# Products of a seven-product block multiplication that add up in one PSUM bank, in the feed-forward stage of a two-layer transformer step

## The chip, the cores and the metric

The kernel runs on one core of one Trainium2 chip. The metric is the device time of one execution in microseconds, the median over repeated runs. The core has five engines that work side by side, each through its own list of instructions in program order, and meet only at semaphores: TensorE (PE, matrix products, written to PSUM), VectorE (DVE), ScalarE (ACT), GpSimd (POOL) and SyncE (SP, which here issues the loads). PSUM has eight banks.

## The reference, cut to what matters

All data are float32. The program computes two layers over 640 tokens (512 sample and 128 prompt). The change touches the last part of each layer, the feed-forward network with 1024 model columns and 2816 hidden ones:

```python
h = rms_norm(x, norm2) * (1.0 + sc2) + sh2
a, u = split(h @ w_ffn_in[l], 2)                 # 1024 -> 2 x 2816
x = x + g2 * ((silu(a) * u) @ w_ffn_out[l])      # 2816 -> 1024
```

## The kernel before

**Split operands.** TensorE multiplies operands that are rounded, so every float32 operand is split into a high part (rounded, ACT, `Copy`) and a low part (operand minus high part, DVE), and each product is three matmuls: high by low, low by high, high by high.

**The stage.** `tail` (L2254) runs the last part of a layer as a list of slabs of weights (`tail_slabs`, L2108): four OUT slabs (output projection of attention), then the FFN in three groups of 8, 8 and 6 hidden tiles of 128, and after each group four BACK slabs, in which the group's result g = silu(a)*u goes through `w_ffn_out` and is added to x; in the first layer the first projections of the next layer follow. A slab of the FFN's input holds the 128 columns of a and the 128 columns of u of one hidden tile f, a "pair". The tiles f = 0 and 1 (IN) are multiplied plainly. The other twenty of a layer (SEVEN; 6, 8 and 6 in the three groups) use a block multiplication with seven products instead of eight: the slab's weights are cut into A11, A12 (columns of a, two halves of the 1024 rows) and A21, A22 (columns of u), the tokens into two halves of 320, and sums of weight blocks S1 to S4 and of token blocks are formed:

- S1 = A21 + A22, S2 = S1 - A11, S3 = A11 - A21, S4 = A12 - S2, formed by POOL in `weight_sums` (L2348);
- P1 = A11 by the first token block, P2 = A12, P3 = S4, P4 = A22, P5 = S1, P6 = S2, P7 = S3, each with its own token operand; a product is 12 matmuls of 128x128 by 128x320;
- a first half = P1 + P2; q = P1 + P6; r = q + P7; a second half = q + P5 + P3; u first half = r + P4; u second half = r + P5.

Before, each product has a PSUM bank of its own. The order on TensorE is P1, P2, P7, P5, P6, P3, P4 (`PRODUCT`, L2104). ACT copies P1 out of PSUM (`f_p`, L2454), DVE makes the other sums with one operation each (L2583 to L2600) and frees the banks, ACT runs silu over both halves of a (L2458), DVE multiplies (L2603), and g is split into `gH` (ACT, L2415) and `gL` (DVE, L2525).

**What sets the order.** `TailPlan` (L2156) writes out by hand which bank each product takes, who frees it, and the ring of weight blocks: the high and low parts of a block of 128x512 lie in one of eight ring slots, and block b may be written when the product that uses block b-8 is done. ACT (`highs`, L2379) and DVE (`lows`, L2483) go through the products' events in order, and at each make the parts of the block eight places on. A sum of weights is written by POOL into the low half of its block's slot, so POOL waits for that slot (`used`, L2279) before it starts a sum, and ACT waits for POOL's sum before it makes the high part. SP loads slab n once all blocks of slab n-2 have their low parts.

**The first pair of a layer** (f = 2) also waits for three sums of token blocks (t1, t2, t3; POOL L2339 and L2341, DVE L2546) and a fourth that replaces a quarter of h (POOL L2346); ACT and DVE split them (`t_high` L2440, `t_low` L2565, `hH` L2445, `hL` L2570).

**The group's end.** The first BACK slab (L2709) goes through its first column tile k by k, each k waiting for that hidden tile's `gL`; the second tile follows as a whole.

Of the kernel before, what the change touches and what calls it, by code (L numbers as in the profile page):

```python
# [118 lines left out]
class Stages:  # L119


    def __init__(self, nc, ctx):
# [107 lines left out]
        self.f_p, self.f_q, self.f_r, self.f_v = (at(f"f_{x}", [P, HALF], x0 + 51200 + 1280 * i) for i, x in enumerate("pqrv"))  # L230
# [1872 lines left out]
A11, A12, S3, S1, S2, S4, A22 = range(7)  # L2103
PRODUCT = ["P1", "P2", "P7", "P5", "P6", "P3", "P4"]  # L2104
FREED_BY_DVE = [None, 1, 3, 4, 2, 5, 6]
# [50 lines left out]
class TailPlan:  # L2156


    def __init__(self, slabs, norms):
        self.events, self.banks, self.waits, self.z = [], {}, {}, []  # L2160
        self.blocks, self.first, self.sums = [], [], {}
        self.at_load, per_slot = [], [0, 0]
        self.x_freed, self.freed = {}, {}
        ev = pair = freed = copied = ones = 0
        last = {}

        def take(key, banks, sem, count):
            self.banks[key] = banks
            self.waits[key] = [last[b] for b in banks if b in last]
            for b in banks:  # L2170
                last[b] = (sem, count)

        for n, slab in enumerate(slabs):
            kind, f0, nk, s = slab
            if n in norms:
                freed += 1
                take(("norm", norms[n]), [2 * pair % 8, 2 * pair % 8 + 1], "tile_freed", freed)
# [3 lines left out]
            self.first.append(len(self.blocks))  # L2181
            tiles = {SEVEN: 7, ROWS: TT, COLS: 1 if s == 4 else 2}.get(kind, 2)
            self.events.append(list(range(ev, ev + tiles)))
            ev += tiles
            if kind == SEVEN:
                ones += 1
                self.freed[n] = freed
                for j in range(7):
                    sem, count = ("tile_freed", freed + FREED_BY_DVE[j]) if j else ("p1_copied", ones)
                    take((n, j), [(2 * pair + j) % 8], sem, count)  # L2190
                freed, pair = freed + 6, pair + 4
                for j in range(7):
                    self.blocks.append((n, j, 0, self.events[n][j]))
                self.sums[n] = 4 * len(self.sums)
            elif kind == ROWS:
                if s % 2 == 0:
                    self.row_pair, pair = pair, pair + 3
                for c in range(TT):
                    key, bank = (n, c), (2 * self.row_pair + c) % 8
                    if s % 2 == 0:  # L2200
                        self.banks[key], self.waits[key] = [bank], [last[bank]] if bank in last else []
# [3 lines left out]
                self.blocks += [(n, k, 0, self.events[n][-1]) for k in range(4)]  # L2205
            else:
                for c in range(tiles):
                    if kind == IN:
                        sem, count = "tile_freed", freed + 2
                    elif kind == COLS:  # L2210
                        copied += 1
                        sem, count = "tile_copied", copied
                    else:
                        freed += 1
                        sem, count = "tile_freed", freed
                        self.x_freed[n, c] = freed
                    take((n, c), [2 * pair % 8, 2 * pair % 8 + 1], sem, count)
                    pair += 1
                if kind == IN:
                    freed += 2  # L2220
                if n in norms:
                    self.blocks += [(n, c, h, self.events[n][-1]) for h in range(2) for c in range(tiles)]
                else:
                    self.blocks += [(n, c, h, self.events[n][c]) for c in range(tiles) for h in range(2)]
# [3 lines left out]
            for u in z_after(slab):  # L2228
                copied += 1
                take(("z", u), [2 * pair % 8, 2 * pair % 8 + 1], "tile_copied", copied)  # L2230
                self.z[n].append((u, ev, copied, pair % 4))
                pair, ev = pair + 1, ev + 1
        self.ready_at = {}
        for b in range(4, len(self.blocks)):
            self.ready_at.setdefault(self.blocks[b - 8][3] if b >= 8 else -1, []).append(b)
# [8 lines left out]
    def index(self, n, c, half):  # L2244

        return next(b for b in range(self.first[n], len(self.blocks)) if self.blocks[b][:3] == (n, c, half))

    def freed_at(self, n, j):


        return self.freed[n] + FREED_BY_DVE[j]


def tail(nc, m, d, L):  # L2254
# [19 lines left out]

    def n_x(j, k):
# [7 lines left out]
    def block_source(b):  # L2283


        n, c, half, _ = plan.blocks[b]
        slab = slabs[n]
        if slab[0] != SEVEN:
            return block_raw(m, n, slab, c, half), None
        if c in (A11, A12, A22):  # L2290
            return block_raw(m, n, slab, int(c == A22), int(c != A11)), None
        return ring_block(m.ring_sum, b, 4), plan.sums[n] + {S3: 1, S1: 2, S2: 3, S4: 4}[c]

    with m.block() as block:
        @block.sync
        def _(sp):
            for j in range(2):
                sp.sem_inc(m.sem(f"slab_loaded{j}"), 16)
            for n in range(2, N):
                sp.wait_ge(m.sem("w_low"), plan.first[n - 1])  # L2300
                load_tail_slab(sp, m, d, L + (slabs[n][0] in (COLS, ROWS)), n, slabs[n], m.sem(f"slab_loaded{n % 2}"))
                if more and n == N - 4:
                    sp.wait_ge(m.sem("tile_done"), plan.events[N - 7][-1] + 1)
# [5 lines left out]
        def _(pool):  # L2309
# [21 lines left out]
            def token_sums():  # L2331


                b11, b12 = m.n_x0[:, :, 0:HALF], m.n_x0[:, :, HALF:T]
                b21, b22 = m.n_x1[:, :, 0:HALF], m.n_x1[:, :, HALF:T]
                t1, t2 = m.t_sum[:, 0, :, :], m.t_sum[:, 1, :, :]
                done = m.sem("t_summed")
                pool.wait_ge(m.sem("sums_done"), 1)
# [484 lines left out]
```

## Time and profile before

| | |
|---|---|
| median of the runs | 2596.45 us (3 runs, 2596.27 to 2596.54) |
| the profiled execution | 2598.4 us, of which the span from the first to the last instruction 2596.6 us |
| TensorE busy in the span | 2417.8 us (93%), 16718 matmuls |
| VectorE busy | 1403.9 us (54%) |
| ScalarE busy | 943.9 us (36%) |
| GpSimd busy | 476.3 us (18%) |
| mean granted TensorE clock | 0.962 of full speed |

A line of the profile names the line of the kernel, the engine, the operation, and what it writes and reads; behind it stand the busy time, and the idle time of that engine just ahead with what ended it. TensorE's matmuls overlap: one is shown as lasting 0.31 us while the next starts 0.147 us after it.

### The profile page before, as it was taken

The page shows a single profiled execution, that of the slowest core. Times are in us where ns is not written, and L with a number is a line of the kernel's source. Part 1 is how long each engine was busy: PE and PEld are TensorE (multiplying, and loading weights), DVE is VectorE, ACT ScalarE, POOL GpSimd, SP SyncE. Part 2 cuts the span into 40 slices and gives each one's busy share as a digit, 9 for nine tenths or more (in the row PEclk, how much of TensorE's full clock was granted, in tenths as well). Part 3 has the DMA queues.
Part 4 walks back from the last instruction along what each step waited for, and adds up shares of the span by engine and source line. Part 5 has one row for each costly group of instructions (what it writes and reads, how often), then busy time and mean ns, then how long its engine had stood idle before and what let it go on. Part 6 is the DMA issues. An engine that isn't in the chain of part 4 may idle for free. (4 is left out here: it accounts for less than half of the span.)

```text
span 2596.6 us, 40454 instructions
## 1 busy us (share of the span) xinstructions
PE 2417.8 (93%) x16718; PEld 2240.6 (86%) x16718; DVE 1403.9 (54%) x2040; ACT 943.9 (36%) x1747; POOL 476.3 (18%) x345
## 2 busy tenths in 40 slices
PE   6988989999998899999999799898999889999997
PEld 5767867799998899999998688677999889999997
DVE  4334657642225784865753446676222458658383
ACT  3433346631122442333335233675111234324241
POOL 1231000000002530413234010000000045133130
PEclk8989999999999999999989899999999999999999
DMA  7233233222222122232220531311222212323221
GB/s 216 90 120 116 66 98 124 74 73 74 74 82 67 45 84 67 82 98 66 82 90 17 171 98 38 124 37 37 79 81 74 70 45 66 97 66 96 68 71 68
DMA packets 246198, 213.52 MB, mean 82 GB/s; under 512 B 8929, under 2 KB 231713, under 8 KB 246017
## 3 DMA queue, kind: packets, MB, share of 16 engines
q1 hardware_dynamic: 239696, 208.10, 26.0%
q10 hardware_dynamic: 5808, 2.17, 0.4%
q8 instruction: 134, 2.20, 0.4%
q0 software_dynamic: 512, 0.66, 0.3%
q14 instruction: 48, 0.39, 0.0%
HBM read 206.46 MB, written 4.46 MB: 81 GB/s over the span
## 5 line engine op out<-in xcount | busy, mean ns | idle before, releaser
L2493 DVE TENSOR_TENSOR ring_low<-raw,ring_high 128x512 fp32r<-128x512 f32 (+1 forms) x282 | 270.9, 984 | 95.3 <-ACT ring_high L2390 95.1
L2390 ACT ACTIVATE ring_high<-raw 128x512 fp32r<-128x512 f32 (+1 forms) x282 | 159.1, 609 | 268.0 <-PE ps L2634 249.5
L1533 DVE TENSOR_TENSOR wL<-raw,wH 128x1024 fp32r<-128x1024 f32 (+1 forms) x46 | 79.8, 1736 | 287.4 <-ACT wH L1474 286.7
L2682 PE MATMUL ps<-hH,ring_low 128*128 128x320 f32 x640 | 199.8, 312 | 4.8 <-issue 4.8
L2682 PE MATMUL ps<-hL,ring_high 128*128 128x320 f32 x640 | 199.5, 312 | 0.0
L2682 PE MATMUL ps<-hH,ring_high 128*128 128x320 f32 x640 | 199.4, 311 | 0.0
L332 PE MATMUL ps<-wH,hL 128*128 128x512 f32 (+1 forms) x460 | 176.1, 383 | 14.7 <-DVEq L998 14.7
L1640 DVE SCALAR_TENSOR_TENSOR xT<-ps,mod,xT 128x512 f32<-128x512 f32 (+1 forms) x128 | 64.6, 546 | 225.7 <-PE ps L2634 225.7
L2634 PE MATMUL ps<-gH,ring_low 128*128 128x320 f32 x704 | 164.1, 315 | 19.0 <-DVE gL L2525 19.0
L369 PE MATMUL ps<-hH,wL 128*128 128x320 f32 x768 | 178.1, 314 | 0.0
L369 PE MATMUL ps<-hL,wH 128*128 128x320 f32 x768 | 176.3, 311 | 0.0
L369 PE MATMUL ps<-hH,wH 128*128 128x320 f32 x768 | 176.2, 311 | 0.0
L332 PE MATMUL ps<-wH,hH 128*128 128x512 f32 (+1 forms) x460 | 173.0, 376 | 0.0
L2634 PE MATMUL ps<-gL,ring_high 128*128 128x320 f32 x704 | 163.1, 314 | 0.0
L2634 PE MATMUL ps<-gH,ring_high 128*128 128x320 f32 x704 | 162.9, 313 | 0.0
L2682 PE MATMUL ps<-t_high,ring_low 128*128 128x320 f32 x480 | 149.4, 311 | 8.4 <-DVE f_r L2589 5.8
L332 PE MATMUL ps<-wL,hH 128*128 128x512 f32 (+1 forms) x400 | 149.6, 374 | 0.0
L2682 PE MATMUL ps<-t_low,ring_high 128*128 128x320 f32 x480 | 148.6, 310 | 0.0
L2682 PE MATMUL ps<-t_high,ring_high 128*128 128x320 f32 x480 | 148.6, 310 | 0.0
L2493 DVE TENSOR_TENSOR ring_low<-ring_sum,ring_high 128x512 fp32r<-128x512 f32 x160 | 120.9, 786 | 50.6 <-POOL ring_sum L2361 28.9
L2634 PE MATMUL ps<-hH,ring_low 128*128 128x320 f32 x464 | 111.6, 323 | 29.9 <-DVEq L2531 16.5
L2356 POOL TENSOR_TENSOR ring_sum<-raw 128x512 f32<-128x512 f32 x40 | 55.6, 1390 | 450.3 <-PE ps L2634 248.5
(320 smaller groups left out, 6107.4 us busy)
## 6 DMA issues: line engine op xcount, KB each, us to landing
raw<-in_w_in SPq DMA_DIRECT2D x56, 1024.0 KB, 5.3
raw<-in_w_ffn_in SPq DMA_DIRECT2D x88, 512.0 KB, 5.0
modw<-in_w_mod SPq DMA_DIRECT2D x24, 1024.0 KB, 5.2
gmod<-in_w_mod SPq DMA_DIRECT2D x16, 1024.0 KB, 7.5
raw<-in_w_ffn_out SPq DMA_DIRECT2D x16, 1024.0 KB, 5.1
raw<-in_w_branch SPq DMA_DIRECT2D x24, 512.0 KB, 3.4
head_w<-in_w_mod SPq DMA_DIRECT2D x8, 1024.0 KB, 12.0
raw<-in_w_out SPq DMA_DIRECT2D x8, 1024.0 KB, 5.2
```

The lines of the kernel that those rows point to most:

```text
L332: last = nc.tensor.matmul(m.ps[:, bank, 0:cols], tok(a[:, k0 + k, :], tt), w[:, k, :], start=(k0 + k == 0 and q == 0), stop=(k0 + k == KT ...
L369: last = nc.tensor.matmul(m.ps[:, 2 * pair + n, 0:HALF], w[:, k, col:col + P], a[:, k0 + k, n * HALF:(n + 1) * HALF], start=(k == 0 and q ...
L1533: nc.vector.tensor_tensor(m.wL[:, slot, 0:n], m.raw[:, slot, 0:n], m.wH[:, slot, 0:n].bitcast(F32), ALU.subtract).then_inc(m.sem("low_read ...
L1640: ins = nc.vector.scalar_tensor_tensor(out=seg, in0=src[c], scalar=g, in1=seg, op0=ALU.mult, op1=ALU.add)
L2356: nc.gpsimd.tensor_tensor(s3, a11, a21, ALU.subtract).then_inc(done, 1)
L2390: nc.scalar.activation(ring_block(m.ring_high, b, src.shape[1], src.shape[2]), src, ACT.Copy).then_inc(m.sem("w_high"), 1)
L2493: nc.vector.tensor_tensor(ring_block(m.ring_low, b, nk, cols), src, ring_block(m.ring_high, b, nk, cols).bitcast(F32), ALU.subtract).then_ ...
L2634: last = nc.tensor.matmul(m.ps[:, bank + h, 0:HALF], w[:, kk, :], a[:, k, h * HALF:(h + 1) * HALF], start=(k == 0 and q == 0), stop=(k == ...
L2682: last = nc.tensor.matmul(m.ps[:, plan.banks[n, i][0], 0:HALF], w[:, k, :], a[:, k, :], start=(k == 0 and q == 0), stop=(k == 3 and q == 2))
```

## The change

- The seven products of a pair take three banks of the two pairs of banks that it had. P1, P6, P7 and P4 add up in one bank, in this order: after P1, ACT copies the bank (that is P1), after P6 again (q = P1 + P6), after P7 again (r = q + P7); after P4 the bank is the first half of u, and DVE multiplies from it. P5 and P3 add up in another, P2 stands alone.
- The order on TensorE is P1 of pair n, P4 and P3 of pair n-1, then P2, P6, P5, P7 of pair n. After a group's last pair P4 and P3 run inside the first BACK slab, between its k-tiles 1 and 2.
- TensorE waits ahead of P6 for the copy of P1, ahead of P7 for that of P6, ahead of P4 for that of P7, and ahead of P3 until DVE has added r to P5's bank.
- The first BACK slab goes by k, both column tiles at each k.
- Silu and the multiply run on halves of 320 tokens.
- POOL forms S1 first, then S2 (into two buffers of its own, `f_s2`), then S3 and S4. It starts S1 when the slot of S1's block is free.
- SP waits for the low part of the last block of slab n-2, which is now that of S4.
- DVE makes the token sums t1 and t3, POOL t2 and the fourth.

The core of the diff. The plan, and POOL's sums of weights:

```diff
-PRODUCT = ["P1", "P2", "P7", "P5", "P6", "P3", "P4"]
-FREED_BY_DVE = [None, 1, 3, 4, 2, 5, 6]
+FACTOR = {"P1": A11, "P2": A12, "P3": S4, "P4": A22, "P5": S1, "P6": S2, "P7": S3}
+BANK = {"P1": 0, "P6": 0, "P7": 0, "P4": 0, "P2": 1, "P5": 2, "P3": 2}
...
+                take((n, 0), [(2 * pair + j) % 8 for j in range(3)])
+                here = [(n, "P1")] + ([] if begins else [(n - 1, "P4"), (n - 1, "P3")]) + \
+                    [(n, p) for p in ("P2", "P6", "P5", "P7")]
+                for x, p in here:
+                    block(x, FACTOR[p], 0, (x, p))
...
             def weight_sums(n):
                 pool.wait_ge(m.sem(f"slab_loaded{n % 2}"), plan.at_load[n])
-                pool.wait_ge(*used(b + S3))
+                pool.wait_ge(*used(b1))
+                nc.gpsimd.tensor_tensor(s1, a21, a22, ALU.add).then_inc(done, 1)
+                pool.wait_ge(done, 4 * i + 1)
+                if i >= 2:
+                    pool.wait_ge(m.sem("w_low"), plan.index(seven[i - 2], S2) + 1)
+                nc.gpsimd.tensor_tensor(s2, s1, a11, ALU.subtract).then_inc(done, 1)
+                pool.wait_ge(*used(b3))
                 nc.gpsimd.tensor_tensor(s3, a11, a21, ALU.subtract).then_inc(done, 1)
```

ACT, the copy out of the shared bank and the order of its work in a slab:

```diff
+            def copy_bank(n, what):
+                f, to = f_of[n], {"P1": m.f_p[:, :], "P6": m.f_q[:, f_of[n] % 2, :], "P7": m.f_r[:, :]}[what]
+                act.wait_ge(m.sem("tile_done"), plan.event[n, what] + 1)
...
+                nc.scalar.activation(to, m.ps[:, plan.banks[n, 0][0], 0:HALF], ACT.Copy
...
                 elif kind == SEVEN:
+                    for (x, what), event in events.items():
+                        if what in ("P1", "P6", "P7"):
+                            copy_bank(x, what)
+                        elif what == "P3":
+                            silu_half(x, 1)
+                        elif what == "P2":
+                            silu_half(x, 0)
+                        if what == "P6" and (n - 1, "P3") in events:
+                            g_high(n - 1)
                         highs(event)
```

DVE, the order of its work in a slab:

```diff
                 elif kind == SEVEN:
+                    for (x, what), event in events.items():
+                        if what == "P4":
+                            multiply_first(x)
+                        elif what == "P3":
+                            add_a(x, 1)
+                        elif what == "P2":
+                            add_a(x, 0)
+                            if (n - 1, "P3") in events:
+                                multiply_second(n - 1)
+                        elif what == "P7":
+                            add_u(x)
+                        if what == "P5" and (n - 1, "P3") in events:
+                            g_low(n - 1)
                         lows(event)
```

TensorE, the waits ahead of a product and the first BACK slab:

```diff
+            def product(n, what):
+                if what == "P6":
+                    pe.wait_ge(m.sem("p_copied"), f - 1)
+                elif what == "P7":
+                    pe.wait_ge(m.sem("q_copied"), f - 1)
+                elif what == "P4":
+                    pe.wait_ge(m.sem("r_copied"), f - 1)
+                elif what == "P3":
+                    pe.wait_ge(m.sem("u_summed"), f - 1)
...
+                elif kind == BACK and s == 0:
+                    for k in range(nk):
+                        if k == 2:
+                            product(n - 1, "P4")
+                            product(n - 1, "P3")
+                        pe.wait_ge(m.sem("g_low"), f_of[n - nk + k] + 1)
+                        for c in range(2):
+                            last = half_tile(n, c, 2 * k // nk, m.gH, m.gL, [k % (nk // 2)])
```

## Rows read from the trace of the kernel before

**Rows 1.** The page's busy times: us (share of the span), instructions.
```profile
PE 2417.8 (93%) x16718; PEld 2240.6 (86%) x16718; DVE 1403.9 (54%) x2040; ACT 943.9 (36%) x1747; POOL 476.3 (18%) x345
```

**Rows 2.** Groups of TensorE's instructions: count, busy us, mean ns, idle before, releasers.
```profile
L2682 PE MATMUL ps<-hH,ring_low 128*128 128x320 f32 x640 | 199.8, 312 | 4.8 <-issue 4.8
...
L2634 PE MATMUL ps<-gH,ring_low 128*128 128x320 f32 x704 | 164.1, 315 | 19.0 <-DVE gL L2525 19.0
...
L2682 PE MATMUL ps<-t_high,ring_low 128*128 128x320 f32 x480 | 149.4, 311 | 8.4 <-DVE f_r L2589 5.8 <-DVE ring_low L2493 2.6
```

**Rows 3.** Timeline of TensorE, first three pairs of layer 0: start us, duration us.
```profile
893.86 0.31 PE L2682 MATMUL ps<-hH,ring_low 128*128 128x320 f32 x1
...
911.89 0.31 PE L2682 MATMUL ps<-hH,ring_low 128*128 128x320 f32 x1
...
927.72 0.31 PE L2682 MATMUL ps<-t_high,ring_low 128*128 128x320 f32 x1
```

**Rows 4.** Timeline of TensorE, gaps: shortest and longest of seven, and the long one.
```profile
1279.07 0.90 PE L2634 MATMUL ps<-gH,ring_low 128*128 128x320 f32 x2 [4.12 <-DVE gL L2525]
...
2170.25 0.39 PE L2682 MATMUL ps<-hH,ring_low 128*128 128x320 f32 x1 [2.40 <-issue]
...
2541.35 0.56 PE L2634 MATMUL ps<-gH,ring_low 128*128 128x320 f32 x2 [3.21 <-DVE gL L2525]
```

**Rows 5.** Stretches behind gaps: from:to, length, TensorE busy (matmuls), granted clock, DMA, GB/s.
```profile
908.56:911.89 3.33, 3.33 (x13) 0.50 0.32 79
983.86:987.11 3.25, 3.25 (x12) 0.52 0.92 316
1145.22:1148.50 3.28, 3.28 (x22) 1.00 0.96 313
1279.07:1284.00 4.93, 4.93 (x19) 0.51 0.49 154
2171.36:2174.79 3.43, 3.43 (x16) 0.50 0.00 1
2245.44:2250.01 4.57, 4.57 (x20) 0.63 0.72 229
2406.87:2410.23 3.36, 3.36 (x12) 0.50 0.95 308
```

**Rows 6.** Timeline of POOL: a token sum, and sums of weight blocks.
```profile
877.83 3.42 POOL L2339 TENSOR_TENSOR t_sum<-n_x 128x1280 f32<-128x1280 f32 x1
...
917.40 1.75 POOL L2358 TENSOR_TENSOR ring_sum<-raw 128x512 f32<-128x512 f32 x1
919.30 1.57 POOL L2361 TENSOR_TENSOR ring_sum<-ring_sum,raw 128x512 f32<-128x512 f32 x1
...
928.03 1.30 POOL L2356 TENSOR_TENSOR ring_sum<-raw 128x512 f32<-128x512 f32 x1 [5.33 <-PE ps L2682]
```

**Rows 7.** Groups of POOL's instructions, FFN of layer 0 (870 to 1320 us).
```profile
L2358 POOL TENSOR_TENSOR ring_sum<-raw 128x512 f32<-128x512 f32 x20 | 28.6, 1432 | 6.3 <-PE ps L2682 6.0
...
L2361 POOL TENSOR_TENSOR ring_sum<-ring_sum,raw 128x512 f32<-128x512 f32 x20 | 27.9, 1393 | 15.2 <-PE ps L2634 8.8 <-PE ps L2682 5.8
```

**Rows 8.** Timeline of ACT, from the last plain tile to the second pair.
```profile
889.82 0.63 ACT L2390 ACTIVATE ring_high<-ring_sum 128x512 fp32r<-128x512 f32 x1 [8.62 <-POOL ring_sum L2356]
...
895.73 0.68 ACT L2432 ACTIVATE f_a<-ps 128x640 f32<-128x640 f32 x1
...
903.19 0.42 ACT L2454 ACTIVATE f_p<-ps 128x320 f32<-128x320 f32 x1
...
918.99 0.62 ACT L2390 ACTIVATE ring_high<-raw 128x512 fp32r<-128x512 f32 x1
919.51 1.14 ACT L2390 ACTIVATE ring_high<-ring_sum 128x512 fp32r<-128x512 f32 x2
920.98 0.63 ACT L2390 ACTIVATE ring_high<-ring_sum 128x512 fp32r<-128x512 f32 x1 [0.32 <-POOL ring_sum L2361]
```

**Rows 9.** Timeline of DVE beside POOL's second sum.
```profile
916.60 1.40 DVE L2603 TENSOR_TENSOR f_u<-f_a,f_u 128x640 f32<-128x640 f32 x1
```

More of the change, by code:

```diff
@@ L2180, in __init__ @@
             self.at_load.append(per_slot[n % 2])
[L2181 to L2184, printed above, removed]
+            tiles = {ROWS: TT, COLS: 1 if s == 4 else 2}.get(kind, 2)
             if kind == SEVEN:
[L2186 to L2194, printed above, removed]
+                take((n, 0), [(2 * pair + j) % 8 for j in range(3)])
+                pair += 2
+                here = [(n, "P1")] + ([] if begins else [(n - 1, "P4"), (n - 1, "P3")]) + \
+                    [(n, p) for p in ("P2", "P6", "P5", "P7")]
+                for x, p in here:
+                    block(x, FACTOR[p], 0, (x, p))
+                if not begins:
+                    freed += 2
+                    self.freed[n - 1, "P4"], self.freed[n - 1, "P3"] = freed - 1, freed
+                    b = self.banks[n - 1, 0]
+                    last[b[0]], last[b[2]] = ("tile_freed", freed - 1), ("tile_freed", freed)
+                freed += 1
+                self.freed[n, "P2"] = freed
+                last[self.banks[n, 0][1]] = ("tile_freed", freed)
             elif kind == ROWS:
@@ L2200, in __init__ @@
                     if s % 2 == 0:
-                        self.banks[key], self.waits[key] = [bank], [last[bank]] if bank in last else []
+                        take(key, [bank])
                     else:
@@ L2217, in __init__ @@
[L2217 to L2222, printed above, removed]
-                else:
-                    self.blocks += [(n, c, h, self.events[n][c]) for c in range(tiles) for h in range(2)]
+                        free((n, c), "tile_copied", copied)
+                    elif kind == IN:
+                        free((n, c), "tile_freed", freed + 2)
+                    else:
+                        free((n, c), "tile_freed", freed + c + 1)
+                        self.x_freed[n, c] = freed + c + 1
@@ new lines, in __init__ @@
+                freed += 0 if kind == COLS else 2
+                if ends:
+                    b = self.banks[n - 1, 0]
+                    last[b[0]], last[b[2]] = ("tile_freed", freed - 3), ("tile_freed", freed - 2)
+                if n in norms or ends:
+                    for h in range(2):
+                        for c in range(tiles):
+                            block(n, c, h, (n, tiles - 1))
+                        if ends and h == 0:
+                            for p in ("P4", "P3"):
+                                block(n - 1, FACTOR[p], 0, (n - 1, p))
+                else:
+                    for c in range(tiles):
+                        for h in range(2):
+                            block(n, c, h, (n, c))
@@ L2229, in __init__ @@
                 copied += 1
-                take(("z", u), [2 * pair % 8, 2 * pair % 8 + 1], "tile_copied", copied)
+                take(("z", u), [2 * pair % 8, 2 * pair % 8 + 1])
+                free(("z", u), "tile_copied", copied)
                 self.z[n].append((u, ev, copied, pair % 4))
                 pair, ev = pair + 1, ev + 1
+        at = {key: e for events in self.events for key, e in events.items()}
+        self.blocks = [(n, what, half, at[key]) for n, what, half, key in self.blocks]
+        self.event = at
         self.ready_at = {}
+        ready = -1
         for b in range(4, len(self.blocks)):
-            self.ready_at.setdefault(self.blocks[b - 8][3] if b >= 8 else -1, []).append(b)
+            ready = max(ready, self.blocks[b - 8][3]) if b >= 8 else -1
+            self.ready_at.setdefault(ready, []).append(b)
     def pair(self, key):
@@ L2242, in next_blocks, with index @@
         return self.ready_at.get(event, ())
[L2244 to L2251, printed above, removed]
+    def index(self, n, what, half=0):
+        return next(b for b in range(self.first_block[n], self.last_block[n] + 1) if self.blocks[b][:3] == (n, what, half))
 def tail(nc, m, d, L):
@@ L2273, in tail @@
             count += 1
+    seven = [n for n in range(N) if slabs[n][0] == SEVEN]
     def n_x(j, k):
@@ L2708, in _ @@
                         for half in range(2):
[L2709 to L2714 removed]
+                            last = half_tile(n, c, half, aH, aL)
                         last.then_inc(m.sem("tile_done"), 1)
```

330 lines of the change are left out of this document (178 added, 152 removed).

## The prediction, made before the changed kernel was run

> **What bounds the kernel now.** First the page's busy times: TensorE works 2417.8 of 2596.6 us [rows 1], so an edit that doesn't shorten TensorE's work can win only idle time there, and loses what idle time it adds. Then TensorE's groups of instructions with the idle time ahead of each [rows 2]. In the FFN the idle time is small and named: 19.0 us ahead of the output projection, ended by gL (six group ends, two layers); 5.8 us ended by f_r, in eight gaps; 2.6 us ended by ring_low; 4.8 us marked "issue". The last two stand at the first pair of a layer (f = 2), where the token sums are still being made. Then the timeline of a steady pair [rows 3]: from 911.89 to 927.72 stand 108 matmuls without a gap, 0.1466 us each, so a product of 12 takes 1.76 us and a pair of seven 12.32. Pairs inside a group already run with TensorE full: nothing can be won there. Last, what a gap does to the clock. Seven gaps of 2.40 to 3.21 us stand in the two FFNs, and one of 4.12 [rows 4]. After five of the seven, and after the long one, the granted clock is near 0.5 for a stretch (the 1.2 GHz level); after the gap ahead of 1145.22 it stays at 1.00 (2.4 GHz) [rows 5], and so after the one of 3.21, where the first two matmuls last 0.56 us together and not 0.90 as at 1279.07 [rows 4]. The extra time is a stretch's length less its matmuls at 0.147: 1.42 (908.56), 1.49, 1.08, 1.63 and 1.60 us, together 7.2 over seven gaps, 1.03 a gap; after the long gap 2.14.
>
> **What the change removes.** (1) Group ends. P4 and P3 of the last pair go between k-tiles 1 and 2 of the first output slab, and that slab needs the last gL only at its last k-tile: five k-tiles of 12 matmuls (8.8 us) later, or three (5.3 us) in the group of six. The chain to be covered is an add, half a silu, a multiply, gH and gL, each under 1 us. So the 19.0 go, with 6 x 0.16 (an idle time is counted from a matmul's modelled end, 0.31 after its start, a pitch is 0.147) and the slow stretches behind them, 1.49 + 1.63 + 1.60 + 2.14 = 6.9: **26.9 us**. (2) The f_r gaps go, as P6 no longer waits for a bank that DVE frees: 8 x (5.8 / 8 + 0.16) = **7.1 us**. (3) First pair of a layer. Now 2.6 + 4.8 idle, 4 x 0.16 and slow stretches of 1.42 + 1.08: 10.5 us for both layers. Afterwards P4, which waited for hL, stands a slab later; but P6 moves from fifth to third place and must wait until ACT has copied P1. That copy stands at 903.19, behind the three t_high and hH [rows 8], and ends at 903.6; P6 could start at 893.86 + 3.52 = 897.38 [rows 3]. So 6.2 us would be the wait with ACT as it is; POOL gives a 3.42 us token sum to DVE [rows 6], which brings this forward by about as much: I take 3.0, with a slow stretch of 1.03, or 8.1 for both layers, and win **2.4** (bounds -5 and +10). Sum of gains 36 us, from 29 to 44.
>
> **What costs nothing.** DVE does five operations on half tiles instead of eight; it doesn't set TensorE's pace. Two more ACT copies (0.42 each) and a second silu call add some 1 us to a pair's ACT work, which delays nothing by itself. The matmuls are the same in number and size; whether a product opens a bank or adds to it changes nothing that the trace could price, as eleven of each twelve add already. SP loads slab n once the low part of S4 of pair n-2 is made (now: of A22 of that pair), and has, as now, most of a pair's 12 us until ACT takes the slab's first block; what waits behind it on SP are later loads only.
>
> **What it adds: a wait in ACT's queue, each pair.** P1, P6, P7 and P4 now share a bank, so P7 must not start until ACT has copied P6, and only P5 (1.76 us) stands between. ACT works in program order. At the event P2 of pair n it runs silu of a half and then the high part of the block eight places on. The order is P1, P4', P3', P2, P6, P5, P7, seven a slab, so eight on from P2(n) is P6(n+1): its factor S2(n+1), which ACT needs from POOL. POOL makes S2 after S1, S1 goes into the ring slot of P5(n+1), and that slot is free when the block eight before, P6(n), has been used. So ACT stands at the high part of S2(n+1) until P6(n) has ended and POOL has made two sums; behind it in ACT's queue is the copy of P6(n), and for that copy P7(n) waits on TensorE. Before, the same queue also stood still for POOL: at 889.82 ACT had waited 8.62 us for a sum, and the silu of f = 1, whose tile was done at 893.86 - 7.04 = 886.8, ran at 895.73 [rows 3, 8]. It cost nothing, since TensorE then waited for no copy of ACT's. That cover is gone.
>
> From the start of P5(n), at full clock:
> - POOL sees P6's end 0.31 after the next product began (927.72 to 928.03) [rows 3, 6].
> - S1 1.43 and S2 1.39, the means of the add and of the dependent subtract [rows 7], with 0.15 between them (917.40 + 1.75 to 919.30) [rows 6].
> - ACT starts 0.11 after POOL's end (919.30 + 1.57 to 920.98) [rows 6, 8].
> - The next ACT instruction follows a high part by 0.52 (918.99 to 919.51), and a copy of 128x320 out of PSUM takes 0.42 [rows 8].
> - The release of TensorE by ACT has no row in the FFN; the nearest is the 0.11 just named; I take 0.10.
>
> Together 4.43, less the 1.76 of P5: **2.67 us a pair**. Ends: with 1.30 a sum (928.03) and 0.05 at the release 2.40; with 1.75 for each, the high part's whole 0.62 and 0.15 at the release 3.50. I take 2.67, since the means of twenty sums are nearer to it than the single rows at the ends.
>
> It happens in each pair that has another pair behind it in its group (after the last pair of a group the eighth block on is a plain one of w_ffn_out): 5 + 7 + 5 a layer, **34** in all, 34 x 2.67 = 91 us. Such a gap is in the trace's range of 2.40 to 3.21 (it will be shown some 0.16 shorter), so I charge it the 1.03 of clock per gap: 35 us. Bounds: no slow stretch, and the longest (1.63) after each. In all 34 x 3.70 = **126 us lost**.
>
> The rest of the ring has slack in this period of 15 us. Counting from P1(n): ACT has done silu of P2's half by about 10.0, while S2 comes at about 12.0, so DVE's add ahead of that silu may be 2 us late. DVE then stands at the low part of S2 behind ACT's; queued behind it are two more low parts, gL and the add of P5's bank. P3(n-1), due at 3.5, needs that add of the pair before, done by about 2.1. P6's own need of P1's copy (2.5) is due at 7.0.
>
> One thing in the trace bears on the 1.43 and 1.39. A sum lasts 1.30 at 928.03 but 1.75 at 917.40 [rows 6], where DVE had begun a multiply of two SBUF tiles at 916.60; that multiply lasted 1.40 [rows 9]. The Trainium skill, page "SBUF — State Buffer", section "Who interferes with whom", has it that a DVE instruction with two SBUF inputs and a GpSimd one that reads SBUF take a shared read port in turn, the second waiting for the whole of the first; the rows agree in kind. By that rule S1 would be free (DVE's add reads PSUM) and S2 held behind DVE's half multiply, an estimate of 2.75 a pair instead of 2.67, or 3 us in all. Nothing above or below rests on it.
>
> **Sum.** Lost 126, won 36: +90 us on the profiled execution of 2598.4 us (a span of 2596.6 and 1.8 around it). The median of the runs shown is 2596.45, 0.08% below; I put the 90 on the median: **2686 us**.
>
> **Rivals.**
> - *The stalls without the clock.* Seven gaps are few, and two kept 1.00. Then 34 x 2.67 - 36 = +55: 2651. Against it: five of seven. Chance 0.25. With a slow stretch after each (7.2 / 5 = 1.44) it would be 34 x 4.11 - 36 = +104: 2700, at the other end of the same case.
> - *Faster: the sum is there in time.* Place: ACT's wait for S2(n+1). If POOL had S2 ready when ACT comes to it at about 10.0, P6's copy would end at 10.5 or so and P7 start on time at 10.56. That decides from S1 beginning 2 us before P6's end. For it: S2 has two buffers of its own, and POOL is idle for most of a pair (5.33 us ahead of 928.03) [rows 6]. Against it: S1 is written into a slot that P6(n) still reads, and POOL waits for P6's count. Price nothing, and the gains stand alone: 2596.45 - 36 = 2560. Chance 0.10.
> - *The gains and a small stall.* If POOL's two sums and ACT's two steps took 2.76 us instead of 4.43, the stall would be 1 us and, if gaps so short leave the clock alone, 34 - 36: no change, 2595. No pair of sums in the rows is that short. Chance 0.03.
>
> **Numbers.** Forecast (stalls and the clock) 0.62, stalls without the clock 0.25, faster 0.10, no change 0.03. The range takes the bounds: 34 x 2.40 - 42 = +40 at the low end, 34 x (2.67 + 1.63) - 29 = +117, and with a stall nearer 3 us some +130 at the high end: 2636 to 2726. It leaves out the last two cases. A measurement of this kernel tells about 0.2% (5 us) from no change: faster 0.10, within 0.03, slower 0.87.
>
> **What would show it.** In the timeline of a pair inside a group: a gap of about 2.5 us on TensorE ahead of P7, ended by ACT's copy into f_q; ACT idle ahead of it, ended by POOL's S2; P5 and P6 back to back. 34 such gaps and none in a group's last pair. Granted clock near 0.5 after most of them. No gap ended by gL at the group ends and none by f_r; ahead of the first pair's P6 a wait of some 3 us. The prediction is wrong if POOL's S2 ends before ACT has finished its silu, if P7 follows P5 without a gap, or if the group ends still wait for gL.

## The result, and the profile after

The changed kernel takes 2681.8 us, the median of four runs (2679.88 to 2683.55), against 2596.49 us for the kernel before: a ratio of 1.0324 (95% interval 1.0306 to 1.0342), **85 us slower**. The forecast was 2686. The profiled execution took 2679.88 us, with a span of 2678.0.

First the page's busy times of the changed kernel, to be laid beside [rows 1]:

```profile
PE 2442.7 (91%) x16718; PEld 2261.7 (84%) x16718; DVE 1303.4 (49%) x1922; ACT 984.6 (37%) x1867; POOL 455.6 (17%) x343
```

The number of matmuls is the same, yet TensorE is busy 24.9 us longer: matmuls that ran at the lower clock, as the rows below show. VectorE has 100 us less work; that this gained any time is not shown.

Then TensorE's groups of the changed kernel (count, busy us, mean ns, idle before, what ended it), the three that answer to [rows 2]:

```profile
L2781 PE MATMUL ps<-t_high,ring_low 128*128 128x320 f32 x480 | 158.0, 329 | 86.7 <-ACT f_q L2470 80.0 <-DVE ring_low L2556 6.7
...
L2781 PE MATMUL ps<-hH,ring_low 128*128 128x320 f32 x640 | 206.7, 323 | 0.0
...
L2730 PE MATMUL ps<-gH,ring_low 128*128 128x320 f32 x704 | 160.4, 309 | 0.0
```

The gains are there: the 19.0 us ended by gL are 0.0, the 5.8 us ended by f_r are gone. The loss has one name, f_q: 80.0 us ended by ACT's copy of P6. In the timeline these are 34 gaps of 2.23 to 2.71 us, mean 2.35, one in each pair that has another pair behind it in its group, and none in a group's last pair.

Where the time goes is read in the timeline of the changed kernel (start us, duration us; in brackets the idle time ahead and what ended it). The first rows are the first pair of layer 0 and a multiply that ran beside no sum, the rest one steady pair:

```profile
875.48 4.21 POOL L2379 TENSOR_TENSOR t_sum<-n_x,t_sum 128x1280 f32<-128x1280 f32 x1
879.78 3.29 POOL L2384 TENSOR_TENSOR n_x<-n_x,t_sum 128x1280 f32<-128x1280 f32 x1
...
897.95 0.42 ACT L2470 ACTIVATE f_p<-ps 128x320 f32<-128x320 f32 x1
...
898.51 0.39 PE L2781 MATMUL ps<-t_high,ring_low 128*128 128x320 f32 x1 [3.32 <-DVE ring_low L2556]
...
979.98 0.49 DVE L2633 TENSOR_TENSOR f_u<-f_a,f_u 128x320 f32<-128x320 f32 x1 [0.21 <-DVE f_a L2606]
...
1094.43 0.31 PE L2781 MATMUL ps<-t_high,ring_low 128*128 128x320 f32 x1
...
1096.19 0.31 PE L2781 MATMUL ps<-t_high,ring_low 128*128 128x320 f32 x1
...
1096.50 1.28 POOL L2396 TENSOR_TENSOR ring_sum<-raw 128x512 f32<-128x512 f32 x1 [4.05 <-DVE ring_low L2556]
...
1097.02 1.11 DVE L2633 TENSOR_TENSOR f_u<-f_a,f_u 128x320 f32<-128x320 f32 x1 [0.21 <-DVE f_a L2606]
...
1097.86 1.39 POOL L2400 TENSOR_TENSOR f_s<-ring_sum,raw 128x512 f32<-128x512 f32 x1
...
1099.37 0.63 ACT L2431 ACTIVATE ring_high<-f_s 128x512 fp32r<-128x512 f32 x1 [2.00 <-POOL f_s L2400]
1099.90 0.42 ACT L2470 ACTIVATE f_q<-ps 128x320 f32<-128x320 f32 x1
...
1100.47 0.39 PE L2781 MATMUL ps<-t_high,ring_low 128*128 128x320 f32 x1 [2.35 <-ACT f_q L2470]
```

P6 runs from 1094.43, P5 from 1096.19. At 1096.50, once P6 is done, POOL starts S1, at 1097.86 S2. ACT has stood idle for 2.00 us when it gets S2 at 1099.37; only then does it copy P6, whose values had lain in PSUM since before 1096.50, and P7 starts at 1100.47. By the pitch it was due at 1096.19 + 1.76 = 1097.95.

From one such gap to the next pass either 14.92 us or 16.45, where seven products take 12.32: the stall itself is 2.60 us, and 1.53 more pass where a slow stretch follows. The stretches view of the changed kernel (length, then busy time with count of PE, PEld, DVE, ACT, POOL, granted clock, DMA share, GB/s) has a pair of each kind, and the slow stretch of the first:

```profile
1100.47:1116.91 16.44, 14.08 (x84) 13.84 (x85) 8.79 (x14) 6.62 (x14) 5.20 (x5) 0.90 0.24 65
1116.91:1131.82 14.91, 12.55 (x84) 12.32 (x85) 8.78 (x14) 6.63 (x14) 5.20 (x5) 1.00 0.26 71
1101.86:1105.29 3.43, 3.43 (x15) 3.43 (x14) 2.68 (x5) 1.08 (x3) 0.00 (x0) 0.50 0.00 0
```

All engines do the same work in both pairs; only the granted clock differs, 0.50 (the 1.2 GHz level) between 1101.86 and 1105.29. Such a stretch stands behind 22 of the 34 gaps. So the change lost 34 x 2.60 + 22 x 1.53 = 88 + 34 = 122 us, and what is left, 122 - 85 = 37 us, it won.

### The profile page after: what moved, and what is told of

The parts are those of the page before. It is cut to its first block and busy times, and to the rows that moved or that the text cites. A ratio compares the mean times of both kernels' runs of the same rounds, so it can differ in the third digit from the quotient of the medians.

```text
span 2678.0 us, 40486 instructions
## 1 busy us (share of the span) xinstructions
PE 2442.7 (91%) x16718; PEld 2261.7 (84%) x16718; DVE 1303.4 (49%) x1922; ACT 984.6 (37%) x1867; POOL 455.6 (17%) x343
## 5 line engine op out<-in xcount | busy, mean ns | idle before, releaser
L2556 DVE TENSOR_TENSOR ring_low<-raw,ring_high 128x512 fp32r<-128x512 f32 (+1 forms) x282 | 225.7, 826 | 137.0 <-ACT ring_high L2431 136.0
L2781 PE MATMUL ps<-t_high,ring_low 128*128 128x320 f32 x480 | 158.0, 329 | 86.7 <-ACT f_q L2470 80.0
L2781 PE MATMUL ps<-hH,ring_low 128*128 128x320 f32 x640 | 206.7, 323 | 0.0
L2781 PE MATMUL ps<-hL,ring_high 128*128 128x320 f32 x640 | 205.2, 321 | 0.0
L2781 PEld LDWEIGHTS ps<-t_high,ring_low 128*128 128x128 f32 x480 | 94.9, 198 | 95.1 <-issue 88.0
L2730 PE MATMUL ps<-gL,ring_high 128*128 128x320 f32 x704 | 160.4, 309 | 0.0
L2730 PE MATMUL ps<-gH,ring_high 128*128 128x320 f32 x704 | 160.4, 309 | 0.0
L2730 PE MATMUL ps<-gH,ring_low 128*128 128x320 f32 x704 | 160.4, 309 | 0.0
L2781 PE MATMUL ps<-t_high,ring_high 128*128 128x320 f32 x480 | 157.2, 327 | 0.0
L2781 PE MATMUL ps<-t_low,ring_high 128*128 128x320 f32 x480 | 156.3, 326 | 0.0
L2730 PE MATMUL ps<-hH,ring_low 128*128 128x320 f32 x464 | 110.9, 321 | 30.3 <-DVEq L2636 16.5
L1503 ACT ACTIVATE gate<-ps 128x640 f32<-128x640 f32 x48 | 33.6, 705 | 269.6 <-PE ps L371 269.6
```

Of the source, the lines that this page charges most:

```text
L1503: nc.scalar.activation(halves(m.gate[:, c, :]), m.ps[:, 2 * c:2 * c + 2, 0:HALF], ACT.Sigmoid).then_inc(m.sem("gates_ready"), 1)
L2556: nc.vector.tensor_tensor(ring_block(m.ring_low, b, nk, cols), src, ring_block(m.ring_high, b, nk, cols).bitcast(F32), ALU.subtract).then_ ...
L2730: last = nc.tensor.matmul(m.ps[:, bank + h, 0:HALF], w[:, kk, :], a[:, k, h * HALF:(h + 1) * HALF], start=(k == 0 and q == 0), stop=(k == ...
L2781: last = nc.tensor.matmul(m.ps[:, plan.banks[n, 0][BANK[what]], 0:HALF], w[:, k, :], a[:, k, :], start=(first and k == 0 and q == 0), stop ...
```

## Experiments

**Is it the place of the copy in ACT's queue?** The theory: P7 waits because the copy of P6 stands behind S2's high part, so moving it ahead removes the gap with nothing else touched. The rival: something else (the bank, DVE, POOL) would hold P7 as long. Run `e1_copy_first`, in ACT's loop:

```diff
                         elif what == "P2":
                             silu_half(x, 0)
+                            continue
+                        if what == "P6":
+                            highs(events[n, "P2"])
```

> Edit: in ACT's order alone, the copy of P6 is put ahead of the high part of S2(n+1); DVE, POOL and TensorE as in the changed kernel. Theory (P7 waits because P6's copy stands behind S2's high part in ACT's queue): the 34 gaps of 2.36 us ahead of P7 go. S2 still reaches ACT 3.19 us after P5's start, and behind it stand g's high part, two more high parts and now the copy of P7, which ends some 6.1 us after P5's start; P4, due at 5.28, waits 0.8 us for it. 34 such gaps ended by f_r, too short for a slow stretch: 2596.5 - 36 + 34 x 0.8 = 2588 us (2570 to 2600). Rival (the shared bank itself costs the time: a copy and a release between two products of one bank): P7 still waits, the time stays near 2682.

Measured: 2584.28 us, ratio 0.9953 (0.9938 to 0.9968). TensorE's groups of this kernel:

```profile
L2784 PE MATMUL ps<-hH,ring_low 128*128 128x320 f32 x640 | 200.1, 313 | 12.1 <-ACT f_r L2470 12.1
...
L2784 PE MATMUL ps<-t_high,ring_low 128*128 128x320 f32 x480 | 152.6, 318 | 6.8 <-DVE ring_low L2559 6.7 <-ACT f_q L2470 0.2
```

The 80.0 us ended by f_q are 0.2. This move of one ACT instruction is worth 97 us, and puts the kernel below the one before. A wait of the same kind is left one product later: the copy of P7 now stands behind S2's high part, and 28 gaps of 0.43 us are ended by f_r, where 34 of 0.8 were expected. The next run, `e2_copies_first_both`, moves the high parts made at P2, P6 and P5 (and their low parts on DVE) behind all of the pair's copies:

```diff
+                        if what in ("P2", "P6", "P5"):
+                            continue
+                        if what == "P7":
+                            for p in ("P2", "P6", "P5"):
+                                highs(events[n, p])
                         highs(event)
```

> Edit: on ACT the high parts of the events P2, P6 and P5 are made after the copy of P7, on DVE their low parts after the add of P5's bank; nothing else. Theory: no copy and no add that TensorE waits for stands behind POOL's sums any more; no gap ahead of P7, P4 or P3, TensorE full inside the groups as before the change, and the change's gains stand alone: 2596.5 - 36 = 2560 us (2552 to 2570). Rival (shared bank): P7, P4 and P3 wait as long as a copy or an add takes after the product, time above 2600.

Measured: 2564.1 us, ratio 0.9875 (0.986 to 0.989). Its groups:

```profile
L2791 PE MATMUL ps<-hH,ring_low 128*128 128x320 f32 x640 | 197.8, 309 | 0.0
...
L2791 PE MATMUL ps<-t_high,ring_low 128*128 128x320 f32 x480 | 153.1, 319 | 6.8 <-DVE ring_low L2561 3.3 <-ACT f_p L2470 3.3
```

No gap is left inside a group; what remains, 6.8 us, is the first pair of each layer. Inside a group neither the shared bank nor the order of the products costs anything by itself.

**Is it POOL's sums after P6's end?** The other end of the same chain: leave ACT's order alone and have S2 earlier. S2 = (A21 - A11) + A22 can be made without S1, in two operations into its own buffer, before the ring slot is free. Run `e3_s2_early` does so; `e4_one_sum` leaves only its last operation behind P6's end; `e5_s1_twice` makes S1 twice, so that three sums stand there. The edits on POOL, in this order:

```diff
+                nc.gpsimd.tensor_tensor(s2, a21, a11, ALU.subtract).then_inc(m.sem("s2_begun"), 1)
+                pool.wait_ge(m.sem("s2_begun"), i + 1)
+                nc.gpsimd.tensor_tensor(s2, s2, a22, ALU.add).then_inc(done, 1)
                 pool.wait_ge(*used(b1))
                 nc.gpsimd.tensor_tensor(s1, a21, a22, ALU.add).then_inc(done, 1)
...
-                nc.gpsimd.tensor_tensor(s2, s1, a11, ALU.subtract).then_inc(done, 1)
```

```diff
-                pool.wait_ge(*used(b1))
-                nc.gpsimd.tensor_tensor(s1, a21, a22, ALU.add).then_inc(done, 1)
...
-                nc.gpsimd.tensor_tensor(s2, s1, a11, ALU.subtract).then_inc(done, 1)
+                nc.gpsimd.tensor_tensor(s2, a21, a11, ALU.subtract).then_inc(m.sem("s2_begun"), 1)
+                pool.wait_ge(m.sem("s2_begun"), i + 1)
+                pool.wait_ge(*used(b1))
+                nc.gpsimd.tensor_tensor(s2, s2, a22, ALU.add).then_inc(done, 1)
+                nc.gpsimd.tensor_tensor(s1, a21, a22, ALU.add).then_inc(done, 1)
```

```diff
                 pool.wait_ge(*used(b1))
+                nc.gpsimd.tensor_tensor(s1, a21, a22, ALU.add).then_inc(m.sem("s1_twice"), 1)
+                pool.wait_ge(m.sem("s1_twice"), i + 1)
                 nc.gpsimd.tensor_tensor(s1, a21, a22, ALU.add).then_inc(done, 1)
```

> Edit: on POOL alone, S2 is formed in its own buffer with two operations (A21 - A11, then + A22) ahead of S1, so it waits for no ring slot; five sums a pair instead of four; ACT's order as in the changed kernel. Theory: S2 is there when ACT comes to it, 1.2 us after P5's start; then 0.53 for the high part, 0.42 for the copy and 0.14 to the release, 2.3 us against 1.76 of P5: a gap of about 0.35 as the profile shows it (0.5 lost a pair), no slow stretch behind it, 2596.5 - 36 + 17 = 2578 us (2562 to 2600). Rival (ACT's own work, not POOL's sum, holds the copy): the gap stays at 2.36 and the time at 2682.

> Edit: on POOL alone, the first of S2's two operations (A21 - A11) is made early, the second (+ A22) waits for the end of P6 as S1 does in the changed kernel, and S1 comes behind it: one sum instead of two between P6's end and ACT's high part. Theory: the gap ahead of P7 is shorter by one sum (1.36 us), about 1.0 shown and 1.2 lost a pair. Clock: in the two traces gaps of 1.2 to 1.3 us brought no slow stretch, so none is expected here: 2596.5 - 36 + 34 x 1.2 = 2601 us (2590 to 2610). Rival on the clock (each gap brings a slow stretch as often as one of 2.36 does, 22 in 34, 1.53 us each): 2635 us.

> Edit: the changed kernel with S1 formed twice by POOL, so that three sums lie between P6's end and ACT's high part of S2. Theory: the gap ahead of P7 grows by one sum and its hand-over, 1.36 us, to 3.7 as shown; 34 x 1.36 = 46 us: 2728 us if slow stretches come as often as in the changed kernel (22 of 34), up to 2748 if behind each. Rival (the 2.36 us come from something else than POOL's sums, which would hide a third): 2682 us.

Measured: no sum behind P6's end 2582.61 us (0.9945, 0.9931 to 0.996), one 2602.98 (1.0024, 1.0014 to 1.0033), two (the change) 2681.8, three 2759.44 (1.063, 1.0614 to 1.0646). One group each, of `e3_s2_early`, `e4_one_sum` and `e5_s1_twice`:

```profile
L2782 PE MATMUL ps<-t_high,ring_low 128*128 128x320 f32 x480 | 152.4, 317 | 20.9 <-ACT f_p L2471 11.5 <-ACT f_q L2471 9.4
```
```profile
L2782 PE MATMUL ps<-t_high,ring_low 128*128 128x320 f32 x480 | 152.6, 318 | 42.3 <-ACT f_q L2471 30.8 <-DVE ring_low L2557 5.8 <-ACT f_p L2471 5.7
```
```profile
L2783 PE MATMUL ps<-t_high,ring_low 128*128 128x320 f32 x480 | 172.2, 359 | 133.1 <-ACT f_q L2472 123.8 <-ACT f_p L2472 9.2
```

The idle time ended by f_q is 9.4, 30.8, 80.0 and 123.8 us: each sum behind P6's end adds to it. The third adds 1.34 us to the gap of a steady pair (2.36 to 3.70), one sum of 1.28 and 0.07 to the next. That is the chain of the prediction, shown from its other end. (The first pair of a layer waits longer ahead of P6 in these kernels: 5.7 us in the first two and 4.6 in the third, instead of 3.3. In all three traces POOL makes one sum more before ACT goes on to the token operands; in the first two DVE's three `t_low` also take 6.46 us together instead of 5.40, while POOL makes sums for the next pair. No run separates the two.)

The *times* of these runs don't go by the stall alone. Steady pairs of `e4_one_sum`, then of `e5_s1_twice`, in the stretches view with the columns as above:

```profile
921.21:934.66 13.45, 12.55 (x84) 12.32 (x85) 8.85 (x14) 6.63 (x14) 7.03 (x6) 1.00 0.29 78
```
```profile
909.26:928.26 19.00, 15.31 (x84) 15.07 (x85) 8.13 (x13) 6.00 (x13) 6.45 (x6) 0.84 0.20 56
928.26:946.05 17.79, 14.09 (x84) 13.85 (x85) 8.97 (x14) 6.63 (x14) 6.47 (x6) 0.90 0.22 60
```

With one sum the pair is 1.13 us over 12.32 (27 of 28 pitches between such gaps lie between 13.44 and 13.46), and the clock stays at 1.00: the rival of 2635 in its expectation, where the gaps are charged for the clock, is out. With three the stall is 2.60 + 1.34 = 3.94 us, and what the pairs (mean 18.29 us) have beyond 12.32 + 3.94 is 2.0 us of clock in each, where the change has 33.7 / 34 = 1.0. The expectation of 2728 to 2748 missed by 11 us, since the price of a gap isn't a constant.

**Do the group ends need only the order by k-tile?** Run `e6_ktile_alone` puts into the kernel before nothing but the first output slab by k, both column tiles at each k:

```diff
+                elif kind == BACK and s == 0:
+                    for c in range(2):
+                        wait_free((n, c))
+                    for k in range(nk):
+                        pe.wait_ge(m.sem("g_low"), f_of[n - nk + k] + 1)
+                        for c in range(2):
+                            last = half_tile(n, c, 2 * k // nk, m.gH, m.gL, [k % (nk // 2)])
...
-                            if kind == BACK and s == 0 and c == 0:
-                                for kk in range(nk // 2):
-                                    pe.wait_ge(m.sem("g_low"), f_of[n - nk + half * nk // 2 + kk] + 1)
-                                    last = half_tile(n, c, half, aH, aL, [kk])
```

> Edit: the kernel before with one part of the change, the first output slab of a group by k-tile (both column tiles at each k, gL awaited k by k); products, banks and queues as before. Theory: the last gL is needed at the slab's last k-tile only, 12 us (or 9) after the slab's start, so the six gaps ended by gL (19.0 us) and the slow stretches behind them (6.9) go, and with 6 x 0.16 the time falls by 26.9: 2596.5 - 27 = 2570 us (2565 to 2576). The f_r gaps (5.8) stay. Rival (the group's end needs P4 and P3 inside the slab): some of the gaps stay, 2580 or more.

Measured: 2596.48 us, ratio 1.0 (0.9991 to 1.001). The expectation missed by 26 us. The group of the output slabs and the timeline at the first group's end:

```profile
L2634 PE MATMUL ps<-gH,ring_low 128*128 128x320 f32 x704 | 163.2, 314 | 19.9 <-DVE f_u L2593 19.9
```
```profile
971.01 0.31 PE L2682 MATMUL ps<-hH,ring_high 128*128 128x320 f32 x1
...
974.04 0.48 DVE L2593 TENSOR_TENSOR f_u<-f_r,ps 128x320 f32<-128x320 f32 x1
...
974.88 0.87 PE L2634 MATMUL ps<-gH,ring_low 128*128 128x320 f32 x2 [3.56 <-DVE f_u L2593]
```

The gaps ended by gL (19.0 us) are gone, and 19.9 us ended by f_u stand in their place. Going by k, the second column tile starts at once, and its banks still hold P7 and P5 of the last pair until DVE has added them. In the change a pair has only three banks, and the second tile's are none of the last pair's: nothing waits for them, the 0.0 at L2730 above. So the gain of 27 us isn't the k order's alone; whether the new banks would give it without that order was not tried.

**The first pair of a layer.** Ahead of P6 of f = 2 the changed kernel waits 3.32 and 3.33 us. The profile puts this down to DVE's ring_low, but the copy of P1 ends at 897.95 + 0.42 = 898.37 and P6 starts 0.14 later, as P7 starts 0.15 after the copy of P6 in the steady pair. Run `e7_first_pair` tests it: to `e2_copies_first_both` it adds that copy ahead of gH and hH, and moves the silu of the first half behind the copy of P6.

```diff
                     highs(events[n, 1])
+                    if f == 1:
+                        copy_bank(n + 1, "P1")
                     g_high(n)
...
-                        elif what == "P2":
+                        if what == "P6":
                             silu_half(x, 0)
```

> Edit: the kernel with ACT's copies ahead of POOL's sums (the second experiment), and for the first pair of a layer ACT's copy of P1 ahead of gH and of the high part of hH; the copy of P6 ahead of silu. Theory on the first pair's wait (3.33 us ahead of P6, which in one layer the profile puts down to ACT's copy f_p and in the other to DVE's ring_low): it is ACT's copy of P1 in both, so both gaps go, with the slow stretches behind them: 2564 - 2 x (3.3 + 0.16 + 1.5 to 2.6) = 2553 us (2548 to 2558). Rival (DVE's low parts hold P6): the gaps stay at 3.3 and the time at 2564.

Measured: 2561.6 us, ratio 0.9872 (0.9855 to 0.9888). A miss by 9 us, though the wait tested is gone. Its groups, then its timeline:

```profile
L2793 PE MATMUL ps<-hH,ring_low 128*128 128x320 f32 x640 | 198.6, 310 | 6.4 <-ACT f_r L2470 6.4
...
L2793 PE MATMUL ps<-t_high,ring_low 128*128 128x320 f32 x480 | 148.5, 309 | 0.6 <-DVE t_low L2687 0.6
```
```profile
904.96 0.48 DVE L2613 TENSOR_TENSOR f_a<-f_p,ps 128x320 f32<-128x320 f32 x1
905.53 0.47 ACT L2457 ACTIVATE f_a<-f_a 128x320 f32<-128x320 f32 x1 [6.17 <-DVEq L2616]
905.90 0.42 ACT L2470 ACTIVATE f_r<-ps 128x320 f32<-128x320 f32 x1
...
906.47 0.38 PE L2793 MATMUL ps<-hH,ring_low 128*128 128x320 f32 x1 [3.21 <-ACT f_r L2470]
```

P6 now waits 0.3 us, so it was ACT's copy of P1 and not DVE. But the same fault came back one product on: the copy of P7 stands behind the silu, ACT waits 6.17 us there for DVE's add, and P4 of the first pair starts 3.21 us late. `e8_silu_last` puts the silu behind the copy of P7 too:

```diff
-                        if what == "P6":
-                            silu_half(x, 0)
                         if what == "P6" and (n - 1, "P3") in events:
                             g_high(n - 1)
...
                         if what == "P7":
+                            silu_half(x, 0)
                             for p in ("P2", "P6", "P5"):
```

> The kernel e7_first_pair with one more move in ACT's queue: the silu of the first half of a now follows the copy of P7 instead of the copy of P6. Theory: the 3.21 us ahead of P4 in the first pair of each layer came from the copy of P7 standing behind that silu, which waits for DVE's add. Then the gaps ended by f_r go (2 x 3.2, and up to 2 x 1.0 of slow clock behind them): 2561.6 - 6.4 to 8.4 = 2553 to 2555 us, no gap over 1 us left in the first pairs, none inside the groups. Rival: the copy of P7 waits for something else in the first pair (token sums, DVE), then the wait stays or turns up ahead of the next product, and the time stays at 2560 to 2562.

Measured: **2554.91 us**, ratio 0.9841 (0.9826 to 0.9856), within the 2553 to 2555 of the theory; the rival of 2560 to 2562 is out. Its groups:

```profile
L2792 PE MATMUL ps<-hH,ring_low 128*128 128x320 f32 x640 | 197.9, 309 | 2.6 <-issue 2.6
...
L2792 PE MATMUL ps<-t_high,ring_low 128*128 128x320 f32 x480 | 148.7, 310 | 0.9 <-DVE t_low L2686 0.6
```

One detail of the expectation missed: a gap of 1.28 us remains in each layer's first pair. The profile calls it "issue"; in this kernel's timeline it ends 0.10 after DVE's hL, which P4 needs, 898.78 + 2.58 = 901.36:

```profile
898.78 2.58 DVE L2691 TENSOR_TENSOR hL<-n_x,hH 128x1280 fp32r<-128x1280 f32 x1
...
901.46 0.38 PE L2792 MATMUL ps<-hH,ring_low 128*128 128x320 f32 x1 [1.28 <-issue]
```

This is the fastest version found, 127 us below the change with the same arithmetic and the same banks.

Last, the estimate that a token sum given to DVE brings the first pair forward by the sum's 3.42 us. Run `e9_t1_on_pool` gives t1 back to POOL in the changed kernel:

```diff
+                nc.gpsimd.tensor_tensor(t1, b12, m.n_x0[:, :, 0:HALF], ALU.subtract).then_inc(m.sem("t1_t3_summed"), 1)
...
-                                nc.vector.tensor_tensor(m.t_sum[:, 0, :, :], b12, m.n_x0[:, :, 0:HALF], ALU.subtract
-                                                        ).then_inc(m.sem("t1_t3_summed"), 1)
```

> The changed kernel with the token sum t1 made by POOL again instead of DVE (as in the kernel before), three token sums in POOL's row. It tests the term of the first pair: the prediction took it that giving one sum of 3.42 us to DVE brings the copy of P1, which stands behind the token operands in ACT's queue, forward by about that, from a wait of 6.2 us ahead of P6 to 3.0 (measured 3.33). Theory: with t1 back on POOL the wait ahead of the first pair's P6 grows from 3.33 to between 5.5 and 6.7 us in each layer, 2 x 2.2 to 3.4 = +4.4 to 6.8 us: 2686 to 2689 us. Rival: the copy of P1 hangs on the splitting by ACT and DVE and not on POOL's sums; then the wait stays at 3.3 and the time at 2682.

Measured: 2687.05 us, ratio 1.0351 (1.0334 to 1.0369), within the expected 2686 to 2689. It is 5 us slower than the change, but the two intervals overlap; the wait shows more than the time. The timeline:

```profile
876.15 3.42 POOL L2379 TENSOR_TENSOR t_sum<-n_x 128x1280 f32<-128x1280 f32 x1
879.65 3.30 POOL L2381 TENSOR_TENSOR t_sum<-n_x,t_sum 128x1280 f32<-128x1280 f32 x1
883.03 3.30 POOL L2386 TENSOR_TENSOR n_x<-n_x,t_sum 128x1280 f32<-128x1280 f32 x1
...
900.45 0.42 ACT L2472 ACTIVATE f_p<-ps 128x320 f32<-128x320 f32 x1
...
901.01 0.61 PE L2781 MATMUL ps<-t_high,ring_low 128*128 128x320 f32 x1 [5.15 <-ACT f_p L2472]
```

The wait ahead of P6 is 5.15 us in each layer instead of 3.32 and 3.33, below the 5.5 to 6.7 expected. So the move of t1 does bring the copy forward, but by 1.8 us and not by 3.42 or the expected 2.2 to 3.4. Part of the difference is in the rows: with t1 on DVE, POOL's t2 took 4.21 us beside DVE's t3, and with t1 on POOL 3.30.

## Where the prediction was right, and where it missed

The sum was lost 126, won 36, +90. Measured between the medians it is +85: lost 122, and 37 won as the remainder.

- **Place and mechanism.** The signs that it named for the steady pairs are in the trace: the gap ahead of P7 ended by f_q, ACT idle ahead of it until POOL's S2, P5 and P6 back to back, 34 gaps and none in a group's last pair. The first two experiments show the copy's place in ACT's queue to be the cause, and the next three POOL's sums as its length. The rival in which S2 is there in time is out: ACT stood idle for 2.00 us before it came. The Trainium skill, page "PSUM — Partial Sum Buffer", section "Engine vs sequencer instructions", says that ScalarE's queue is strictly first in, first out; the trace agrees, with a copy that was ready standing 2.00 us behind a high part that was not.
- **The stall, 2.67 forecast, 2.60 measured.** The rows of the steady pair give, from P5's start: 0.31 to POOL, S1 1.28, 0.08 between the sums, S2 1.39, 0.12 to ACT, 0.53 for the high part, copy 0.42, 0.15 to TensorE. That is 4.28, and less the 1.76 of P5 it is 2.52; another 0.07 comes from P7's first matmul, behind which the next starts after 0.22 instead of 0.147. The 1.43 for S1 and 0.15 between the sums were too high, the release at 0.10 too low. 34 x 0.07 = 2.4 us of the miss of 5.
- **The clock, 35 forecast, 34 measured**, from 22 gaps at 1.53 rather than from 34 at 1.03. The size came out near by some luck: the price came from seven gaps only, though from gaps of about this length; `e4_one_sum` and `e5_s1_twice` show that it couldn't have been carried over to gaps of 0.9 or 3.6 us. The rival without the clock (2651) is out for the change by the row at 0.50; it is what held for `e4_one_sum`.
- **The gains.** Group ends, f_r gaps and the first pair's old waits were 26.9 + 7.1 + 10.5 = 44.5 us. `e8_silu_last` keeps two short waits in each layer's first pair, 1.28 ahead of P4 and 0.30 ahead of P6, so 2 x (1.28 + 0.30 + 2 x 0.16) = 3.8 us. By that it should lie 44.5 - 3.8 = 40.7 below the kernel before; it lies 2596.5 - 2554.9 = 41.6 below, with an interval of about 4 us either way. The total is borne out, the split is not: the 27 was argued from the k order and the place of P4 and P3, and the k order alone gave nothing (`e6_ktile_alone`). The prediction did not say that the second column tile's banks must be free as well.
- **The first pair: 3.0 forecast, 3.33 shown, and a real wait of 3.33 + 0.16 = 3.49.** This is the step that failed in its working. It took the whole 3.42 of a token sum off a wait of 6.2; the sum is worth 1.8 (`e9_t1_on_pool`). That the result came out near was luck, as the starting point was too high as well: without the move the wait is 5.15 + 0.16 = 5.3.
- **The shared read port.** The prediction set an estimate of 2.75 beside its 2.67, by the Trainium skill, page "SBUF — State Buffer", section "Who interferes with whom". The trace has it the other way round: S1 came first (1096.50), and DVE's half multiply, two SBUF inputs, lasted 1.11 beside it (1.39 to 1.41 in the other 27 pairs where a sum ran) and 0.49 at 979.98 with no sum running. So the longer time fell on DVE, for which TensorE was not waiting there; S2 lasted 1.39, as the mean of the kernel before. That the two wait for each other is what this page of the Trainium skill says, and the trace agrees. The measured 2.60 is below both figures of the prediction.

## What to carry to other kernels

When products begin to share a PSUM bank, a copy out of it that was idle work for ACT becomes a step of TensorE's chain: put it in ACT's program order ahead of everything that waits for a slower engine, and ask the same of the next copy, since each repair here uncovered the same fault one product later. Here the order of work on ACT, with DVE's low parts moved to match, is the difference between 3.2% slower and 1.6% faster. A short wait that recurs in every pair costs its length times its count, and then the clock, whose price has to be read from gaps of the same length that recur in the same way.

## What the hardware showed that was not expected

- **The clock after a gap.** The 34 gaps of 0.78 to 1.20 us in `e4_one_sum` were followed by no slow stretch; of the 34 of 2.23 to 2.71 us in the change, 22 were; of the 34 of 2.96 to 3.71 us in `e5_s1_twice`, all, at 2.0 us a gap in steady pairs. Length alone doesn't decide it: behind single gaps of 3.27 and 3.37 us at group ends of `e6_ktile_alone`, and behind the 3.32 ahead of P6 in the first pair of the change's layer 0, the clock stayed at 1.00. What else decides was not tested. The two pairs shown of the change do the same work, and one has the stretch and the other not, so the cost of gaps near 2.4 us can only be given as a mean.
- **DVE and POOL slow each other in the first pair.** POOL's t2 took 4.21 us beside DVE's t3 and 3.30 where t1 was on POOL (`e9_t1_on_pool`); DVE's t3 took 2.83 us in the change and 1.49 in that run. Moving a sum of 3.42 us away brought 1.8.
- **The releaser that the profile names can be the wrong one of several.** Ahead of the first pair's P6 the changed kernel's profile names DVE's ring_low, `e9_t1_on_pool`'s names ACT's f_p; moving the copy removed the wait.
